# Compressing the cached keys and values: two stages of 8 samples, or one pipeline of 16 with the turns inside the product

## The diff under test

Keys and values become one block: one prologue multiplies position rows and prompt blocks of both by w1, and one pipeline of 16 (8 samples of keys, then 8 of values) follows. Within a unit the first two banks of the next sample's turns stay in front of the product; the other six stand between its matmuls (after matmuls 3, 8, 13, 17, 22 and 26), and the hidden rows are turned after matmul 19 and multiplied by w2 after 24. Each of the 16 units gets one prompt round and two sample rounds of the top-k.

```diff
-def stage_compress(k, which):
+def stage_compress(k):
...
+    KINDS = "kv"
+    LAST = 2 * NS + 1
+    def kind_of(n):
+        return KINDS[n] if n < 2 else KINDS[(n - 2) // NS]
...
-                t = KC if keys else VC
-                sp.dma_start(xt[:, 1, 0, 0:G * T].rearrange("p (g c) -> p g c", g=G), k.proj[t:t + 2, :, 0:T].rearrange("g p c -> p g c")).then_inc(prompt_in, 16)
-                with sp.Fori(0, NS) as s:
-                    for hf in range(2):
-                        sp.wait_ge(turned, s * 8 + (4 * hf + 4))
-                        load_pages(k, sp, k.i["cache_nsa_cmp_" + which], pg[:, hf], arrived[hf], s, hf * (PG // 2), PG // 2)
+                for i, which in enumerate(KINDS):
+                    sp.dma_start(pe_n[:, i, :], k.i["cmp_pe_" + which][0]).then_inc(w_got, 16)
+                    sp.dma_start(w2[:, i, :, :], k.i["cmp_w2_" + which][0].rearrange("(c d) n -> d c n", d=P)).then_inc(w_got, 16)
+                for i, t in enumerate((KC, VC)):
+                    sp.dma_start(xt[:, 1, i, 0:G * T].rearrange("p (g c) -> p g c", g=G), k.proj[t:t + 2, :, 0:T].rearrange("g p c -> p g c")).then_inc(prompt_in, 16)
+                for i, which in enumerate(KINDS):
+                    with sp.Fori(0, NS) as s:
+                        for hf in range(2):
+                            sp.wait_ge(turned, s * 8 + (8 * NS * i + 4 * hf + 4))
+                            load_pages(k, sp, k.i["cache_nsa_cmp_" + which], pg[:, hf], arrived[hf], s, hf * (PG // 2), PG // 2)
...
+                pe.wait_ge(w_got, 64)
+                for i in range(2):
+                    mm = pe.transpose(ps[:, 6, i * CB:(i + 1) * CB], pe_n[:, i, :], k.ident[0:CB, 0:CB])
+                mm.then_inc(pe_turned, 1)
                 pe.wait_ge(pe_kept, 1)
-                for l in range(CB):
-                    a = l % 4
-                    mm = pe.matmul(ps[32 * a:32 * a + 32, 2, 0:CH], pe_t[:, l:l + 1].broadcast_to([P, 32]), w1[:, l, :], start=(l < 4), stop=(l >= CB - 4))
-                mm.then_inc(parts, 1)
-                pe.wait_ge(prompt_in, 16)
-                for l in range(CB):
-                    a = l % 4
-                    blocks = xt[:, 1, 0, 0:G * T].rearrange("p (n l) -> p n l", l=CB)[:, :, l]
-                    mm = pe.matmul(ps[32 * a:32 * a + 32, 3, 0:CH], blocks, w1[:, l, :], start=(l < 4), stop=(l >= CB - 4))
-                mm.then_inc(parts, 1)
-                def hidden(b):
+                pe.wait_ge(prompt_in, 32)
...
+                    pe.wait_ge(k.w1_in[which], 16)
                     for l in range(CB):
-                        rows = xt[:, b, :, :].rearrange("p g (n l) -> p (g n) l", l=CB)[:, :, l]
-                        mm = pe.matmul(ps[:, b, 0:CH], rows, w1[:, l, :], start=(l == 0), stop=(l == CB - 1))
-                    mm.then_inc(hid, 1)
-                def second(j2, n):
+                        a = l % 4
+                        pe.matmul(ps[32 * a:32 * a + 32, 2, i * CH:(i + 1) * CH], pe_t[:, i, l:l + 1].broadcast_to([P, 32]), k.w1[which][:, l, :], start=(l < 4), stop=(l >= CB - 4))
+                    for l in range(CB):
+                        a = l % 4
+                        blocks = xt[:, 1, i, 0:G * T].rearrange("p (n l) -> p n l", l=CB)[:, :, l]
+                        mm = pe.matmul(ps[32 * a:32 * a + 32, 3, i * CH:(i + 1) * CH], blocks, k.w1[which][:, l, :], start=(l < 4), stop=(l >= CB - 4))
+                    mm.then_inc(parts, 1)
...
+                def hidden_rows(m, l, which):
+                    rows = xt[:, m % 2, :, :].rearrange("p g (n l) -> p (g n) l", l=CB)[:, :, l]
+                    return pe.matmul(ps[:, m % 2, 0:CH], rows, k.w1[which][:, l, :], start=(l == 0), stop=(l == CB - 1))
+                def turn_hidden(j2, n):
                     pe.wait_ge(act_done, j2 + (n + 1))
                     for c in range(2):
                         mm = pe.transpose(ps[:, 6, c * P:(c + 1) * P], hc[:, c * P:(c + 1) * P], k.ident)
                     mm.then_inc(hid_turned, 1)
+                def second(j2, n):
...
-                def turn_rows(j2, s):
-                    for hf in range(2):
-                        pe.wait_ge(arrived[hf], j2 * (8 * 16) + 8 * 16 * (s + 1))
-                        for c in range(4):
-                            pe.wait_ge(kept, j2 * 8 + (8 * s + 4 * hf + c + 1))
-                            for g in range(G):
-                                for q in range(2):
-                                    mm = pe.transpose(ps[:, 4 + c % 2, g * 256 + q * P:g * 256 + (q + 1) * P], pg[:, hf, 2 * c + q, g * P:(g + 1) * P], k.ident)
-                            mm.then_inc(turned, 1)
-                def unit(j2, n, last=False):
+                def turn_rows(j2, m, c8):
+                    hf, c = c8 // 4, c8 % 4
+                    if c == 0:
+                        pe.wait_ge(arrived[hf], j2 * (8 * 16) + 8 * 16 * (m + 1))
+                    pe.wait_ge(kept, j2 * 8 + (8 * m + c8 + 1))
+                    for g in range(G):
+                        for q in range(2):
+                            mm = pe.transpose(ps[:, 4 + c % 2, g * 256 + q * P:g * 256 + (q + 1) * P], pg[:, hf, 2 * c + q, g * P:(g + 1) * P], k.ident)
+                    mm.then_inc(turned, 1)
+                TURN = {3: 2, 8: 3, 13: 4, 17: 5, 22: 6, 26: 7}
+                def unit(j2, m, last=False):
                     if not last:
-                        turn_rows(j2, n)
-                    second(j2, n - 1)
-                    pe.wait_ge(kept, j2 * 8 + (8 * n + 2))
-                    hidden((n - 1) % 2)
-                turn_rows(0, 0)
+                        turn_rows(j2, m, 0)
+                        turn_rows(j2, m, 1)
+                    pe.wait_ge(kept, j2 * 8 + (8 * m + 2))
+                    for l in range(CB):
+                        mm = hidden_rows(m - 1, l, kind_of(m + 1))
+                        if l in TURN and not last:
+                            turn_rows(j2, m, TURN[l])
+                        if l == 19:
+                            turn_hidden(j2, m)
+                        if l == 24:
+                            second(j2, m)
+                    mm.then_inc(hid, 1)
+                for c8 in range(4):
+                    turn_rows(0, 0, c8)
                 pe.wait_ge(parts_kept, 2)
-                pe.matmul(ps[:, 2, CH:2 * CH], k.const[:, C_FIRST:C_FIRST + 1].broadcast_to([P, P]), x[:, :], start=True, stop=True).then_inc(pe_mm, 1)
-                pe.matmul(ps[:, 1, 0:CH], k.const[:, C_BLK:C_BLK + P], e[:, :], start=True, stop=True).then_inc(hid, 1)
+                pe.matmul(ps[:, 2, :], k.const[:, C_FIRST:C_FIRST + 1].broadcast_to([P, P]), sums[:, 0, :], start=True, stop=True).then_inc(pe_mm, 1)
+                for i in range(2):
+                    mm = pe.matmul(ps[:, 1, i * CH:(i + 1) * CH], k.const[:, C_BLK:C_BLK + P], sums[:, 1, i * CH:(i + 1) * CH], start=True, stop=True)
+                mm.then_inc(hid, 2)
+                for c8 in range(4, 8):
+                    turn_rows(0, 0, c8)
+                turn_hidden(0, 0)
...
+                def unit(j2, m):
+                    act.wait_ge(hid, j2 + (m + 1))
+                    keep_rows(j2, m, range(2))
+                    exp(j2, m)
+                    keep_rows(j2, m, range(2, 6))
+                    keep_hidden(j2, m)
+                    keep_rows(j2, m, range(6, 8))
...
-                ROUNDS_S = TOPK_S // 8 // NS
                 sample = [(k.mask_s[:, :], best[0:NS, TT - 1, :])]
                 prompt = [(k.mask[:, off(i):off(i + 1)], best[:, i - 1, :]) for i in range(1, TT)]
-                if keys:
-                    picks = [(sample, ROUNDS_S - 1, picked_s)]
-                else:
-                    picks = [(prompt, TOPK_P // 8 // NS, picked_p), (sample, 1, picked_s)]
+                picks = [(prompt, TOPK_P // 8 // (2 * NS), picked_p), (sample, TOPK_S // 8 // (2 * NS), picked_s)]
+                def unit(j2, n):
+                    silu(j2, n)
+                    for what in picks:
+                        pick(j2, n - 1, *what)
+                    keep_out(j2, n)
                 for scores, _, picked in picks:
                     dve.sem_inc(picked, len(scores))
                 dve.wait_ge(pe_mm, 1)
-                dve.tensor_copy(pe_b[:, :], ps[:, 2, CH:2 * CH]).then_inc(step, 1)
-                dve.wait_ge(step, 1)
+                dve.tensor_copy(pe_b[:, :, :], ps[:, 2, :].rearrange("p (i c) -> p i c", i=2)).then_inc(bias, 1)
+                dve.wait_ge(bias, 1)
+                silu(0, 0)
+                keep_out(0, 0)
+                unit(0, 1)
                 with dve.Fori(0, NS // 2) as j:
-                    for n in range(2):
-                        silu(j * 2, n)
-                        for what in picks:
-                            pick(j * 2, n, *what)
-                        keep_out(j * 2, n)
-                silu(0, NS)
-                keep_out(0, NS)
```

(159 more changed lines are left out.)

## The computation

```python
def compress(kr, pe, w1, w2, nb):
    b, _, g, d = kr.shape
    blk = kr[:, :nb * CMP_BLOCK].reshape(b, nb, CMP_BLOCK, g, d) + pe[None, None, :, None, :]
    blk = jnp.transpose(blk, (0, 1, 3, 2, 4)).reshape(b, nb, g, CMP_BLOCK * d)
    return jax.nn.silu(blk @ w1) @ w2
...
k_cmp = compress(kc_all, cmpw[0], cmpw[1], cmpw[2], nb)
v_cmp = compress(vc_all, cmpw[3], cmpw[4], cmpw[5], nb)
```

## The kernel as it stood

| | before |
|---|---|
| time, median of 3 (lowest to highest) | 3240.89 us (3238.18 to 3242.6) |
| span of the profiled execution | 3241.6 us |
| mean granted TensorE clock | 0.943 of full speed |
| PE / DVE / ACT busy over the span | 91% / 42% / 22% |
| from 1243 to 1264 us (keys, steady): PE / DVE / ACT busy | 19.61 / 16.89 / 4.88 us of 21, clock 1.00 |
| from 1425 to 1446 us (values, steady): PE / DVE / ACT busy | 19.61 / 13.55 / 4.88 us of 21, clock 1.00 |
| first product of keys / last product of values ends | starts at 1181.9 / ends at 1545.8 us |
| one SiLU chain on DVE (L1138 to L1144), keys, in the product's period | 4.4 us with its wait for ScalarE |
| one prompt round (three MAX8, three replacements) | 2.96 us |
| the load of the values' w1 (L880) | issued at 1126.4 us, landed 15.6 us later |
| PE idle for pages that had not landed, in the prologue of keys | 3.22 and 2.17 us |

### One profiled run, no edit

One profiled execution on the slowest core, in us unless ns is written; L12 is line 12 of the kernel. 1 busy time (PEld: TensorE's weight loads), 2 busy tenths in 40 slices (PEclk: granted clock), 3 DMA queues, 4 the chain that ended last, 5 costly groups with the idle time before them and its releaser, 6 DMA issues. The chain is left out here.

```text
span 3241.6 us, 56390 instructions
## 1 busy us (share of the span) xinstructions
PE 2938.7 (91%) x22144; PEld 2604.9 (80%) x22144; DVE 1365.9 (42%) x2213; ACT 711.1 (22%) x1085; POOL 131.9 (4%) x150
## 2 busy tenths in 40 slices
PE   7699999999995879798889798897999999999897
PEld 3499999999993468688554465797999999999897
DVE  2422252222243547566573377435444333433434
ACT  2211222111221122121000255322222222222222
POOL 0000030000140000000000000000000000000000
PEclk8799999999996989899897799998999999999898
DMA  9666666676646643131789745432233333333421
GB/s 340 227 195 193 183 197 221 210 239 214 198 124 161 205 138 104 56 109 52 231 269 308 234 131 173 141 91 67 82 97 97 94 98 97 98 93 114 118 79 53
DMA packets 594873, 496.86 MB, mean 153 GB/s; under 512 B 37148, under 2 KB 515885, under 8 KB 593885
## 3 DMA queue, kind: packets, MB, share of 16 engines
q1 hardware_dynamic: 527912, 408.44, 42.5%
q10 hardware_dynamic: 58992, 60.59, 5.7%
q0 software_dynamic: 7840, 26.10, 2.1%
HBM read 460.02 MB, written 48.70 MB: 157 GB/s over the span
## 5 line engine op out<-in xcount | busy, mean ns | idle before, releaser
L146 PE MATMUL psum<-h_high,w_high 128*128 128x260 f32 x4992 | 1010.4, 284 | 21.6 <-DVE w_low L133 21.6
L146 PE MATMUL psum<-h_high,w_low 128*128 128x260 f32 x4992 | 1007.8, 284 | 0.0
L146 PE MATMUL psum<-h_low,w_high 128*128 128x260 f32 x4992 | 1006.2, 283 | 0.0
L146 PEld LDWEIGHTS psum<-h_high,w_high 128*128 128x128 f32 x4992 | 771.1, 189 | 35.9 <-issue 30.1
L146 PEld LDWEIGHTS psum<-h_high,w_low 128*128 128x128 f32 x4992 | 771.6, 189 | 0.0
L146 PEld LDWEIGHTS psum<-h_low,w_high 128*128 128x128 f32 x4992 | 769.5, 189 | 0.0
L133 DVE TENSOR_TENSOR w_low<-w,w_high 128x2048 fp32r<-128x2048 f32 x162 | 371.6, 2295 | 548.2 <-ACT w_high L128 548.2
L128 ACT ACTIVATE w_high<-w 128x2048 fp32r<-128x2048 f32 x162 | 309.1, 1909 | 461.3 <-PE psum L146 361.2
L628 DVE COPY pj_out<-psum 128x260 f32<-128x260 f32 x66 | 28.3, 429 | 387.4 <-PE psum L146 387.4
L576 ACT ACTIVATE pj_out<-psum 128x260 f32<-128x260 f32 x66 | 25.6, 387 | 590.3 <-PE psum L146 590.3
L199 PE MATMUL psum<-w,c 128*32 128x512 f32 x768 | 104.3, 656 | 25.6 <-DMA w<-in_w_ada 16.9
(11 more groups left out here) (357 smaller groups left out, 2729.2 us busy)
## 6 DMA issues: line engine op xcount, KB each, us to landing
w<-in_w_ada SPq DMA_DIRECT2D x96, 1024.0 KB, 7.7
w<-in_w_in_att SPq DMA_DIRECT2D x65, 1024.0 KB, 11.6
w<-in_w_in_conv SPq DMA_DIRECT2D x64, 1024.0 KB, 6.1
proj<-pj_out POOLq DMA_DIRECT2D x66, 260.0 KB, 4.7
cz_pgk<-in_cache_nsa_cmp_k SPq DMA_DIRECT2D x128, 128.0 KB, 2.2
cz_pgv<-in_cache_nsa_cmp_v SPq DMA_DIRECT2D x128, 128.0 KB, 2.1
w<-in_w_out_att SPq DMA_DIRECT2D x16, 1024.0 KB, 6.6
w<-in_w_out_conv SPq DMA_DIRECT2D x16, 1024.0 KB, 5.9
```

The costliest lines, as they stand in the source:

```text
L146: mm = pe.matmul(k.psum[:, banks + hf, 0:HC], w[:, kt, :], x[:, kt, hf * HC:(hf + 1) * HC], start=(kt == 0 and m == 0), stop=(kt == KT - 1 ...
```

## On the chip

The edit saved 1.7% of the run time.

| | before | after |
|---|---|---|
| time, median of 4 (lowest to highest) | 3240.72 us (3238.18 to 3242.6) | 3189.08 us (3183.96 to 3191.92) |
| ratio, with its 95% interval | | 0.9833 (0.9821 to 0.9846) |
| span of the profiled execution | 3241.6 us | 3182.3 us |
| from the copy of the scores (L971) to the mask of the samples' top-k | 1147.7 to 1551.7 us: 404.0 | 1142.7 to 1492.8 us: 350.1 |

The stage is 53.9 us shorter in the two traces. Of the 59.3 us between the spans, 5.0 arose ahead of it, in code that the change leaves alone: over six profiled kernels the copy L971 starts anywhere from 1142.7 to 1147.7 us. The medians differ by 51.6 us.

What follows compares the result with a forecast made beforehand. The prediction took TensorE to bound the stage. Gains of 31 us (periods) and 35 (joint), less 8 (first prologue) and 2 (last unit), made 56 us, so 3185 us, range 3173 to 3201.

Steps and rivals of the forecast that it cites:

- The bound and the mechanism: Steady units: TensorE sets the 21.0 us period; 6.47 us between products include waits for ScalarE that the change removes.
- Which engine comes next: VectorE in each unit: needs 17.6 us of work, fitting under the 18.8 us period with a little to spare.
- The period: Time per steady unit on TensorE: falls from 21.0 to about 18.8 us, 2.2 less.
- The rival in the prediction: Product/turn switches or late copies: eight insertions cost some 0.5 us each, 22.9 us a unit, time 3250; slower: 0.02.
- The count of periods: Inside the keys' and values' runs: fourteen shortened periods of 21.0 us, giving 31 us.
- The start: First prologue: the values' position-row and prompt-block products move in and cost 7 to 10 us, 8 in the sum.
- The joint: Last product of keys to first of values: 39.7 us becomes an ordinary gap of some 4.3, giving 35 us.
- the end: Last unit: the top-k rounds outlast a product without turns, costing about 2 us.

## Afterwards

### Why the prediction was right in its total and wrong in two of its terms

Faster by 56 us, at 3185, was forecast; 51.6 us, at 3189.08, was measured. The main cause is that TensorE sets the time of this stage and that two kinds of idle time on it went away: the turns set between the matmuls, alone, in two stages as before (and with the top-k dealt out evenly), gave 3204.42 us where the kernel before gave 3242.49 in the same session, 38.1 us less; the single pipeline of 16 alone, with the turns ahead of the product, gave 3222.42, 20.1 less. Together they give 51.6, some 7 less than the two apart. In the traces the stage is 37.7 us shorter with the first, 22.1 with the second and 53.9 with both. The two overlap because each shortens the start of the values' stage: the turns alone take 5.2 us off it, and the single pipeline does away with it whole. The single pipeline with the top-k dealt as before took 3189.42 us, so the third part of the change gives nothing of its own.

Point by point, in the traces (us; the stage counts from the copy of the samples' scores, L971, to the start of the mask of their top-k, the last step of that top-k):

| stretch | forecast | before | after | difference |
|---|---|---|---|---|
| copy of the scores to the first product | 7 to 10 more | 34.1 | 37.2 | +3.1 |
| the 14 intervals between products inside keys and inside values | -31 | 293.3 | 271.0 | -22.2 |
| start of the last product of keys to the first of values | -35 | 55.2 | 19.3 | -35.9 |
| start of the last product to the mask | 2 more | 21.4 | 22.5 | +1.1 |
| stage | -56 | 404.0 | 350.1 | -53.9 |

- **The bound and the mechanism were right.** TensorE is recorded busy 21.00 of 21 us in the steady stretch, where it was 19.61, and from 1185 to 1480 us nothing has it waiting. Which engine comes next was right too: VectorE works 17.2 us of 19.33 (17.6 in the forecast) and idles some 2.2. With 19.1 us of work on VectorE in a unit, in the kernel with the top-k dealt as before, the period was still 19.33. One detail was misread: the hidden rows waited for ScalarE once in a unit, 0.74 us, and not twice.
- **The period was mis-sized.** The forecast had 18.8 us, the sum of TensorE's work, and 19.33 was measured. The missing term is the change from the product to other work, 0.09 to 0.10 us each, of which a unit has nine. The sum closes with it: 64 instructions of the product at 0.223 us, 32 transposes at 0.109 and 0.66 for the hidden rows are 18.45, and nine changes make 19.3. With the same work between the matmuls in three pieces instead of eight, so with four changes, it makes 18.8, and 18.83 was measured. That the forecast's sum equals this figure is chance, as its 14.53 us for the product held some 0.2 us that are not product. The waits recorded before come to only 1.39 us and the period still fell by 1.66, because the record draws out the end of a piece: eight transposes are recorded 1.04 to 1.15 us long and take 0.87 when more work follows at once. The rival in the prediction had such a cost as its mechanism and put it at about 0.5 us a piece.
- **The count of periods was too simple.** The forecast took all 14 intervals at 21.0 before the change. The last of keys and the last of values took 20.0, since TensorE had nothing to turn there and waited 3.54 us for the SiLU.
- **The start was wrong by a whole step.** The prediction let the values' position and prompt products push the first product back by 7 to 10 us and gave the turns between the matmuls no part in the start. One pipeline with the turns in front starts its first product 12.2 us later than the kernel before (46.4 against 34.1): 6.9 for the values' two products of 3.45 us each, 3.0 more ahead of the first multiplication, which now stands behind the load of both prompts' rows, 1.0 for four small loads instead of two, and 1.1 because the keys' position products met the lower clock for longer (a granted clock of 0.61 over 1145 to 1160 us, against 0.71). Against that stands what the turns give back at the start, since the first product needs two banks of the second sample and no longer all eight: 34.1 fell to 25.1 with two stages, and 46.4 to 37.2, or to 40.2 in other kernels alike up to there, with one pipeline.
- **The joint was right**, 35 us forecast and 35.9 found, and the end nearly so: the rounds of the top-k outlast the last product by 1.1 us, where 2 was forecast.
- **Two errors cancelled, so the total is close in part by luck.** The intervals were taken 8.8 us too well and the start 4 to 7 us too badly; by the single parts, the turns were worth more (38.1 us) than the 31 forecast for them, and the single pipeline less (20.1) than 25.

The wait of 3.1 us in the start is put down to the prompts' rows by the trace and the kernel's text alone: the trace names no releaser, but the two loads were issued from 1147.7 us on and took a median of 4.2 us to land, and TensorE went on at 1153.06. No kernel with that wait put back behind the first multiplication was run.

"TensorE: Matmul & The Clock Gate" in the Trainium skill, section Step-by-step: what each phase is for, says that TensorE pulls a weight load ahead of running matmuls, so that the next tile's weights load while this one computes. The trace agrees within a run of like instructions (0.223 us each, each with a weight load of its own, and no gap between them) and shows that a change to transposes still leaves 0.09 to 0.10 us.

### What to carry to other kernels

Where the busiest engine takes turns with another over two buffers, work of a third buffer set between the pieces takes that wait away, and the first result also comes sooner, since less has to be ready before it: look at the start of the pipeline and not at its period alone. Interleave in as few pieces as the buffers allow, as each change of kind has a price. When two parts of a change shorten the same stretch, time each alone; their gains do not add up in full.

### What the runs showed that was not expected

- A change from the product to transposes on TensorE costs 0.09 to 0.10 us even though nothing is waited for. Five such changes less in each of 16 units took the period from 19.33 to 18.83 us. Why it costs this is open.
- The start of the stage differs by 3 us between executions of the same instructions. In the changed kernel the position products of the keys took 4.92 us, with a median instruction of 379 ns, and the first product came 37.2 us after the copy of the scores. In the kernel with three pieces and in the one with the top-k dealt as before, the same up to there, the median was 634 ns, these products took 6.50 and 6.32 us, and the first product came after 40.2 us in both. The granted clock over the 15 us that begin 2.3 us after the copy was 0.66 in the first and 0.54 in the other two. So about 1.5 us of the difference are seen in these products, at the lower of the two clock levels for longer. The changed kernel gave 1.4 us of it back at once: the first eight instructions of its first product took 3.41 us, and 2.03 in the kernel with the top-k dealt as before. The two stages are 350.1 and 350.7 us long. The profiled execution of the changed kernel, 3183.96 us, was also the shortest of its four.
